# Prompt compression in plain fp32 between the fifth and sixth KV blocks, gate block in a corner of `extras`, local caches copied in eight pieces

## The chip, the cores and the metric

The program runs on one core of one Trainium2 chip. The metric is device microseconds of one execution of the program. Engines are PE (TensorE; PEld is its weight loading), DVE (VectorE), ACT (ScalarE), POOL (GpSimd) and SP (SyncE, which here only issues DMAs). Each has its own instruction stream, in order; they wait for one another by semaphores.

## The reference, cut to what matters

One step of a two-layer decoder for 512 prompt tokens and 8 x 8 sample tokens. The second layer's mixer is a sparse attention that projects queries, three K/V pairs and gates, compresses the first K/V pair into blocks, attends over three branches and merges them by the gates:

```python
z = h @ w_in
q = z[..., :qw]...; kv = z[..., qw:qw + kvw].reshape(B, T, 3, 2, NSA_KV, NSA_HD)
gates = jax.nn.sigmoid(z[..., qw + kvw:])...
# compress_blocks, for keys and for values: two halves of 16 tokens, 64 channels, 128 hidden units
for r in range(rc):
    hid = hid + jnp.einsum('bcpgd,pdf->bcgf', xc[:, r:r + nb] + pe[r][:, None, :], w1[r])
return jax.nn.gelu(hid) @ w2
...
new_win = buf[:, -wb:]     # sample: the last 512 rows of the window buffer and the 8 new ones
```

The prompt has 32 chunks of 16 tokens, so its compression is small; each of the 8 sample rows compresses 256 chunks later.

## The kernel before, in words

All weights are split: ACT copies a block of `ring` (four slots of 1 MB) rounded into `w_hi`, POOL subtracts it into `w_lo` (in place of the raw block), and PE forms hi x hi, hi x lo and lo x hi in three fast matmuls (type fp32r). SP loads the blocks, a slot ahead of PE by the ring; PE raises `blk_done` when it has left one. Six phases follow one another: `f0`, `even`, `f1`, `f2`, `odd`, `f3`; the `f` phases are feed-forward layers (22 in-blocks and 12 out-blocks each), `odd` is the attention above.

`odd` has 11 blocks in front of its attention: four of queries, six of K/V (c = 0 to 5, five token tiles each, L2080, with two key projections, L1762, after c = 2 and c = 4), and one of 48 gate columns. When PE has left all 11, the **prompt compression** runs: POOL loads `w2` (L743, L744); PE multiplies the positions by the raw `w1` (L2123, 32 matmuls of one column, plain fp32, two instructions each); PE turns the gate rows (L2128) and ACT copies them to `gates` (L961); ACT and DVE/POOL split `w1` (L1000, L1404, L748); DVE turns the chunks out of `ptile`, ACT and DVE split those (L967, L1383); PE forms the hidden layer by `hidden_phase` (L2111 to L2113: 8 phases of 12 fp32r matmuls, 128 columns each); then gelu and the second layer (L2143, L2147). SP has before that loaded `ptile`, `peT` (16 small DMAs, L631) and raw `w1` (8 DMAs each for keys and values, L639), and issues one copy of the window caches to their output (L642, 8064 KB from HBM to HBM).

Then comes **prompt attention**: 32 units of four heads, from scores (L2166) over a maximum on DVE (L1440), an exponential on ACT (L1021), a scaling with the gates on POOL (L800), transposes (L2195, L2189) and products (L2212, L2217) on PE. Its loops are written out by hand, two units ahead on each engine. Before its first scaling POOL's stream holds, in this order: after `q_free` 13 (the gates are copied) 8 DMAs of the sample's gates to a scratch tensor (L752), a wait until all have landed, 3 DMAs back (L755), then gathers of the sample's pages (L761). Sample decoding follows, whose hidden phases use the split `w1`.

Of the kernel before, what the change touches and what calls it, by code (L numbers as in the profile page):

```python
# [15 lines left out]
P = 128  # L16
# [29 lines left out]
WIN = 512  # L46
# [103 lines left out]
def bass_hybrid_trunk_step(nc, a, consts, cdram, outs):  # L150
# [6 lines left out]
    with ctx:  # L157
# [141 lines left out]
        def pieces(name, i):  # L299


            if name[0] != "f":
                return [(P, 0, RB if name == "even" or i < 10 else DK * 48)]
# [63 lines left out]
        w1_raw = [ring[:, s, :].rearrange("p (r k f) -> p r k f", r=2, k=8) for s in (3, 0)]  # L367
# [9 lines left out]
        sp3 = w_["sp"].rearrange("p (u n) -> p u n", u=3)  # L377
        pts = w_["pt"].rearrange("p (u n) -> p u n", u=2)
# [26 lines left out]
        ps_mx, ps_nb, ps_l, ps_cf = [s_["pst"][:, i * 16:(i + 1) * 16] for i in range(4)]  # L405
        kst = [extras[:, s, 0:5 * 256].rearrange("p (i n) -> p i n", i=5) for s in range(2)]
# [22 lines left out]
        pc_in = sem("pc_in")  # L429
        pe_in = sem("pe_in")  # L430
# [3 lines left out]
        w1_low = [sem("w1_low0"), sem("w1_low1")]  # L434
# [103 lines left out]
        def _(sp):  # L538
# [79 lines left out]
            for c in range(6):  # L618
                load_block(n0 + 4 + c, [kblock(w_in_odd, NH * HD + c * 256, 256, (n0 + 4 + c) % RING)])
            load_block(n0 + 10, [kblock(w_in_odd, NH * HD + 6 * 256, 48, (n0 + 10) % RING)])  # L620

            for c in range(2):
                sp.wait_ge(kv_out[c], 2 * 16)
            for q in range(4):
                sp.dma_start(ptile[q * 32:(q + 1) * 32, :],
                             cmp_p[0].rearrange("(c q p) k g d -> q c (p k g d)", q=4, p=4)[q]).then_inc(pc_in, 16)
            for q in range(4):
                for v in range(2):
                    for r in range(2):
# [3 lines left out]
                            .then_inc(pe_in, 16)  # L633
            for v in range(2):
                assert (n0 + 7 + v) % RING == (3, 0)[v]
                sp.wait_ge(blk_done, n0 + 7 + v + 1)
# [5 lines left out]
            sp.dma_start(win_s[:, 0:WIN - DT], cache_win[:, DT:WIN]).then_inc(win_out, 16)  # L642
            for c in range(2):
                sp.wait_ge(kv_out[c], 6 * 16)
            for b in range(DB):
# [26 lines left out]
            sp.wait_ge(win_out, 16)  # L672
# [4 lines left out]
        def _(pool):  # L677
            def low(name, i):

                s = (BLK0[name] + i) % RING  # L680
                pool.wait_ge(hi_ready, SPL0[name] + i + 1)
                for r, c0, c1 in pieces(name, i):
# [62 lines left out]
            pool.memset(w2k[:, 0, HD:P], 0.0).then_inc(zeroed, 1)  # L745
            pool.memset(w2k[:, 1, 0:HD], 0.0).then_inc(zeroed, 1)
            pool.wait_ge(w1_high, 2)
            pool.tensor_tensor(w1_lo[:, 1], w1_raw[1], w1_hi[:, 1].bitcast(F32), ALU.subtract).then_inc(w1_low[1], 1)  # L748
# [29 lines left out]
            pool.wait_ge(hb_ready, 1)  # L778
            pool.wait_ge(w1_high, 2)
            pool.wait_ge(w1_low[0], 1)  # L780
            pool.wait_ge(w1_low[1], 1)
            chunk_loads(0, 0)
            pool.wait_ge(blk_done, blk_pos["odd"] + 11)
            chunk_loads(0, 1)
# [29 lines left out]
            for n in range(NU):  # L814
# [3 lines left out]
                prompt_scale(n + 2, 0)  # L818

# [25 lines left out]
        def _(act):  # L845
# [5 lines left out]
            def high(name, i):  # L851

                n = BLK0[name] + i
                s = n % RING
                act.wait_ge(ring_full[s], full_at(n))
# [90 lines left out]
            for z in range(8):  # L946
                act.wait_ge(q_ready, z + 1)
                act.activation(hv(qT[:, z, :]), halves(z % 4), ACT.Copy, scale=C("qscale")[:, z:z + 1]).then_inc(q_free, 1)
                if z % 2 == 1:
                    high("odd", z // 2 + 3)  # L950
            for r in range(2):
                for i in range(2):
                    high("odd", 7 + 2 * r + i)
                for gp in range(2):
                    z = 8 + 2 * r + gp
                    act.wait_ge(q_ready, z + 1)
                    act.activation(hv(kT[:, r, gp, :]), halves(3), ACT.Copy).then_inc(q_free, 1)
            act.wait_ge(q_ready, 13)
            act.activation(hv(gate_rows[0:48]), halves(0)[0:48], ACT.Sigmoid).then_inc(g_rows, 1)
            act.wait_ge(gt_ready, 1)  # L960
            act.activation(gates[:, 0:TT, :], bank(2, TT * 48).rearrange("p (i n) -> p i n", i=TT), ACT.Copy)  # L961
            act.activation(gates[0:TS, TT, :], bank(2)[0:TS, TT * 48:(TT + 1) * 48], ACT.Copy).then_inc(q_free, 1)

# [1473 lines left out]
```

## Time and profile before

| | |
|---|---|
| runs, us | 3138.89, 3141.97, 3143.57; median 3141.97 |
| the profiled execution, us | 3144.69 |
| its span, first to last instruction, us | 3142.9 |
| busy, us (share of the span) | PE 2990.6 (95%), PEld 2582.5 (82%), DVE 1165.4 (37%), POOL 927.5 (30%), ACT 914.1 (29%) |
| mean granted PE clock | 0.975 |
| HBM read, written, MB | 326.57, 14.58 |

The profile is of one execution, and lies 2.7 us above the median. Times in it count from the span's start. A busy PE is not one at its peak; what a stretch is worth is read from the wait that ends last in it. A granted clock of 1.00 is 2.4 GHz, 0.50 is 1.2 GHz.

### The profile page before, as it was taken

The page shows a single profiled execution, that of the slowest core. Times are in us where ns is not written, and L with a number is a line of the kernel's source. Part 1 is how long each engine was busy: PE and PEld are TensorE (multiplying, and loading weights), DVE is VectorE, ACT ScalarE, POOL GpSimd, SP SyncE. Part 2 cuts the span into 40 slices and gives each one's busy share as a digit, 9 for nine tenths or more (in the row PEclk, how much of TensorE's full clock was granted, in tenths as well). Part 3 has the DMA queues.
Part 4 walks back from the last instruction along what each step waited for, and adds up shares of the span by engine and source line. Part 5 has one row for each costly group of instructions (what it writes and reads, how often), then busy time and mean ns, then how long its engine had stood idle before and what let it go on. Part 6 is the DMA issues. An engine that isn't in the chain of part 4 may idle for free.

```text
span 3142.9 us, 49613 instructions
## 1 busy us (share of the span) xinstructions
PE 2990.6 (95%) x21525; PEld 2582.5 (82%) x21525; DVE 1165.4 (37%) x2684; ACT 914.1 (29%) x1488; POOL 927.5 (30%) x486
## 2 busy tenths in 40 slices
PE   8999999999999999999995799999999997999998
PEld 8989977599898898997985458888788873798996
DVE  1111145411111411114101667777777762411123
ACT  2111121121111211111201555555555652221120
POOL 3333431133333333342412442112111111233331
PEclk9999999999999999999995899999999999999999
DMA  5223222232333222323343003555555562232231
GB/s 153 79 79 88 88 84 98 54 81 78 91 88 85 77 82 78 87 90 62 100 119 121 19 1 121 190 213 193 198 202 205 212 200 96 67 85 84 81 96 52
DMA packets 282897, 336.00 MB, mean 107 GB/s; under 512 B 47061, under 2 KB 233685, under 8 KB 264880
## 3 DMA queue, kind: packets, MB, share of 16 engines
q1 hardware_dynamic: 260008, 188.15, 20.9%
q0 software_dynamic: 21216, 139.89, 12.6%
q10 hardware_dynamic: 1456, 4.78, 0.4%
q8 instruction: 171, 2.80, 0.4%
q14 instruction: 46, 0.38, 0.0%
HBM read 326.57 MB, written 14.58 MB: 109 GB/s over the span
## 4 chain that ended last, share of the span: by engine, by line
PE 85%; DVE 7%; DMA 3%; ACT 2%; issue 1%; POOL 1%; DVEq 0%; ACTq 0%; PEldq 0%
PE psum L1762 35%; PE psum L1884 5%; PE psum L1885 5%; PE psum L1886 5%; PE psum L1943 4%; PE psum L2111 3%; PE psum L2080 3%; PE psum L2113 3%; PE psum L2112 3%; PE psum L2303 2%; DMA big<-in_cache_l_slc_kv,idx 2%; PE psum L1826 2%; PE psum L1822 2%; PE psum L2195 1%; PE psum L2283 1%
## 5 line engine op out<-in xcount | busy, mean ns | idle before, releaser
L683 POOL TENSOR_TENSOR w_lo<-ring,w_hi 128x2048 fp32r<-128x2048 f32 (+3 forms) x161 | 675.1, 4196 | 1271.0 <-ACT w_hi L857 1271.0
L1762 PE MATMUL psum<-x_hi,w_hi 128*128 128x288 f32 (+1 forms) x2704 | 580.5, 296 | 8.4 <-DVE h_both L1264 5.7
L1762 PE MATMUL psum<-x_hi,w_lo 128*128 128x288 f32 (+1 forms) x2704 | 579.8, 296 | 0.0
L1762 PE MATMUL psum<-x_lo,w_hi 128*128 128x288 f32 (+1 forms) x2704 | 579.4, 296 | 0.0
L1762 PEld LDWEIGHTS psum<-x_hi,w_hi 128*128 128x128 f32 (+1 forms) x2704 | 435.6, 189 | 11.1 <-issue 8.6
L1762 PEld LDWEIGHTS psum<-x_hi,w_lo 128*128 128x128 f32 (+1 forms) x2704 | 435.8, 189 | 0.2
L1762 PEld LDWEIGHTS psum<-x_lo,w_hi 128*128 128x128 f32 (+1 forms) x2704 | 435.6, 188 | 0.2
L857 ACT ACTIVATE w_hi<-ring 128x2048 fp32r<-128x2048 f32 (+3 forms) x161 | 281.6, 1755 | 453.7 <-DMA ring<-in_w_ffn_in 216.7
L1259 DVE TENSOR_TENSOR h_both<-act_tmp,psum 128x576 fp32r<-128x576 f32 x88 | 66.4, 754 | 877.0 <-ACT act_tmp L885 877.0
L2111 PE MATMUL psum<-ch_hi,w_hi 128*128 128x256 f32 (+1 forms) x1056 | 322.5, 305 | 15.5 <-DVE ch_lo L1383 15.5
L2113 PE MATMUL psum<-ch_hi,w_lo 128*128 128x256 f32 (+1 forms) x1056 | 304.1, 288 | 0.0
L885 ACT ACTIVATE act_tmp<-psum 128x576 f32<-128x576 f32 x88 | 57.3, 651 | 848.5 <-PE psum L1762 816.5
L2112 PE MATMUL psum<-ch_lo,w_hi 128*128 128x256 f32 (+1 forms) x1056 | 304.0, 288 | 0.0
L1884 PE MATMUL psum<-w_hi,h_both 128*128 128x512 f32 (+1 forms) x704 | 280.9, 399 | 0.0
L1885 PE MATMUL psum<-w_lo,h_both 128*128 128x512 f32 (+1 forms) x704 | 274.6, 390 | 0.0
L1886 PE MATMUL psum<-w_hi,h_both 128*128 128x512 f32 (+1 forms) x704 | 274.0, 389 | 0.0
L2111 PEld LDWEIGHTS psum<-ch_hi,w_hi 128*128 128x128 f32 x1056 | 207.0, 196 | 33.7 <-issue 18.9
L2112 PEld LDWEIGHTS psum<-ch_lo,w_hi 128*128 128x128 f32 x1056 | 207.6, 197 | 0.2
L2113 PEld LDWEIGHTS psum<-ch_hi,w_lo 128*128 128x128 f32 x1056 | 207.5, 196 | 0.0
L967 ACT ACTIVATE ch_hi<-w_room 128x512 fp32r<-128x512 f32 (+1 forms) x264 | 163.8, 622 | 149.7 <-DVE w_room L1542 135.0
L1542 DVE STREAM_TRANSPOSE w_room<-ring 128x512 f32<-128x512 f32 x256 | 180.4, 705 | 9.3 <-PE psum L2113 2.6
L1383 DVE TENSOR_TENSOR ch_lo<-w_room,ch_hi 128x512 fp32r<-128x512 f32 (+1 forms) x264 | 175.7, 667 | 3.3 <-ACT ch_hi L967 3.3
(276 smaller groups left out, 4018.2 us busy)
## 6 DMA issues: line engine op xcount, KB each, us to landing
ring<-in_w_ffn_in SPq DMA_DIRECT2D x168, 512.0 KB
ring<-in_w_ffn_out SPq DMA_DIRECT2D x32, 1024.0 KB
extras<-in_cache_l_win_kv SPq DMA_DIRECT2D x8, 1024.0 KB, 6.7
out<-in_cache_l_win_kv SPq DMA_DIRECT2D x1, 8064.0 KB
ring<-in_w_ffn_out SPq DMA_DIRECT2D x8, 768.0 KB
ring<-in_w_in_even SPq DMA_DIRECT2D x6, 1024.0 KB
ring<-in_w_in_odd SPq DMA_DIRECT2D x6, 1024.0 KB
ring<-in_w_ffn_out SPq DMA_DIRECT2D x8, 512.0 KB
```

The costliest lines, as they stand in the source:

```text
L683: ins = pool.tensor_tensor(w_lo[0:r, s, c0:c1], ring[0:r, s, c0:c1], w_hi[0:r, s, c0:c1].bitcast(F32), ALU.subtract)
L857: ins = act.activation(w_hi[0:r, s, c0:c1], ring[0:r, s, c0:c1], ACT.Copy)
L967: act.activation(ch_hi[:, u, :, 0:n], ch_raw[:, u, :, 0:n], ACT.Copy).then_inc(ch_high, 1)
L1383: dve.tensor_tensor(ch_lo[:, u, :, 0:n], ch_raw[:, u, :, 0:n], ch_hi[:, u, :, 0:n].bitcast(F32), ALU.subtract)\
L1542: dve.transpose(ch_raw[:, pl].rearrange("p k (t c) -> p t k c", t=2), chunk_pairs[G % 2][:, :, c0:c0 + 256].rearrange("p t (k c) -> p t k ...
L1762: last = pe.matmul(out[:, c], lhsT, rhs[:, c * TH:(c + 1) * TH], start=start, stop=stop)
L1884: pe.matmul(out, a, hi[0:n, kk, :], start=first, stop=False)
L1885: pe.matmul(out, a, lo[0:n, kk, :], start=False, stop=False)
L1886: last = pe.matmul(out, h_lo[0:n, k, tok(i)], hi[0:n, kk, :], start=False, stop=end)
L2111: pe.matmul(out, w1_hi[:, v, r, 2 * pl + dh, :], hi, start=pl + dh + r == 0, stop=False)
L2112: pe.matmul(out, w1_hi[:, v, r, 2 * pl + dh, :], lo, start=False, stop=False)
L2113: last = pe.matmul(out, w1_lo[:, v, r, 2 * pl + dh, :], hi, start=False, stop=pl + dh + r == 5)
```

## The change

- The prompt's compression leaves the place behind the gate block. PE does it in two parts, keys between the second and third token tile of c = 4 and values at the same place of c = 5 (`prompt_phases`): 16 one-column matmuls and 16 matmuls of 128 columns each, all in plain fp32 from the raw `w1` and unsplit chunks. ACT and DVE follow with `prompt_hidden`, `prompt_sum` and the gelus; the second layer stands between c = 5 and the gate block.
- `w1` raw lies in ring slots 2 and 3 instead of 3 and 0, so SP can load it after c = 2 and c = 3. The split of `w1`, which the sample still needs, moves into prompt attention in four parts: ACT after units 1 to 4, DVE after units 3 to 6. POOL takes no part of it any more.
- The gate block is loaded into a corner of `extras`, behind the fourth K/V block's load, with the 16 small `peT` loads ahead of the last two K/V blocks. `w2` is loaded by POOL after c = 3.
- Of the two first page gathers of compressed chunks, the second moves behind unit 10 of prompt attention.
- The window caches are copied in eight pieces, one behind each of the in-blocks 2 to 9 of `f1`.

```diff
-        w1_raw = [ring[:, s, :]... for s in (3, 0)]
+        w1_raw = [ring[:, s, :]... for s in (2, 3)]
...
+        ch_p = w_["sp"][:, 0:1024].rearrange("p (u k c) -> p u k c", u=4, k=8)
+        gate_w = extras[:, 0, 5 * 256:5 * 256 + DK * 48]
+        gate_hi = sb("gate_hi", [P, DK * 48], F32R, over="extras", skip=RB + 5 * 256)
+        gate_lo = sb("gate_lo", [P, DK * 48], F32R, over="extras", skip=5 * 256)
...
# SP
+                        if f == 1 and h == 0 and 2 <= j < 2 + DB:
+                            sp.dma_start(win_s[j - 2, 0:WIN - DT], cache_win[j - 2, DT:WIN]).then_inc(win_out, 16)
...
-            sp.dma_start(win_s[:, 0:WIN - DT], cache_win[:, DT:WIN]).then_inc(win_out, 16)
...
# POOL, in the loop over c
-            pool.wait_ge(blk_done, blk_pos["odd"] + ODD_SPLIT)
-            for g2 in range(2):
-                pool.dma_start(w2k[:, g2, g2 * HD:(g2 + 1) * HD], cmp_w2[0]).then_inc(n_in, 16)
-            pool.dma_start(w2v, cmp_w2[1]).then_inc(n_in, 16)
...
-            pool.tensor_tensor(w1_lo[:, 1], w1_raw[1], w1_hi[:, 1].bitcast(F32), ALU.subtract).then_inc(w1_low[1], 1)
+                if c == 3:
+                    pool.wait_ge(blk_done, blk_pos["odd"] + 8)
+                    for g2 in range(2):
+                        pool.dma_start(w2k[:, g2, g2 * HD:(g2 + 1) * HD], cmp_w2[0]).then_inc(n_in, 16)
+                    pool.dma_start(w2v, cmp_w2[1]).then_inc(n_in, 16)
...
+            pool.wait_ge(blk_done, blk_pos["odd"] + 11)
             chunk_loads(0, 0)
-            pool.wait_ge(blk_done, blk_pos["odd"] + 11)
-            chunk_loads(0, 1)
...
+                if n == 10:
+                    pool.wait_ge(w1_low, 4)
+                    chunk_loads(0, 1)
...
# ACT, prompt attention
+                if 1 <= n < 5:
+                    w1_high_part(n - 1)
...
# DVE, prompt attention
+                if 3 <= n < 7:
+                    w1_low_part(n - 3)
...
# PE
+            def prompt_phases(v):
+                if v == 0:
+                    pe.wait_ge(pe_in, 16 * 16)
+                pe.wait_ge(w1_in[v], 8 * 16)
+                pe.wait_ge(q_free, 10 + 2 * v)
+                for j in range(16):
+                    last = pe.matmul(bank(6 + v)[:, 500:501], w1_raw[v][:, j // 8, j % 8, :], a_["peT"]..., start=j == 0, stop=j == 15)
+                last.then_inc(hb_ready, 1)
+                for pl in range(4):
+                    pe.wait_ge(ch_turned, 4 * v + pl + 1)
+                    for dh in range(2):
+                        src = ch_p[:, pl].rearrange("p (g h) c -> p g h c", h=2)[:, :, dh]
+                        for r in range(2):
+                            last = pe.matmul(bank(6 + v)[:, r * 256:r * 256 + KV * 32], w1_raw[v][:, r, 2 * pl + dh, :], src, ...)
+                    last.then_inc(ch_used, 1)
...
                 for i in range(TT + 1):
+                    if c >= 4 and i == 2:
+                        prompt_phases(c - 4)
...
-            for i in range(XP):
-                pe.wait_ge(ch_low, i + 1)
-                if i % 4 == 0:
-                    pe.wait_ge(w1_low[i // 4], 1)
-                hidden_phase(i // 4, i % 4, 32)
```

PE's stream behind the gate block, before the change (`act_tmp` holds the positions, `ring` the raw `w1`, `stat` the gate rows, `ch_hi` and `ch_lo` the chunks; 93 more rows of the last kind follow):

```order
L1762 MATMUL psum<-x_lo,w_hi 48x288 x2
L1762 MATMUL psum<-x_hi,w_lo 48x288 x2
L2123 MATMUL psum<-act_tmp,ring 128x1 [waits q_ready,w1_in1,w1_in0,q_free,pe_in,n_in]
L2123 MATMUL psum<-act_tmp,ring 128x1 x31
L2128 MATMUL psum<-cst,stat 128x48 [waits g_rows]
L2128 MATMUL psum<-cst,stat 128x48 x3
L2128 MATMUL psum<-cst,stat 64x48
L2111 MATMUL psum<-ch_hi,w_hi 128x128 [waits ch_low,w1_low0,kv_sb,q_free]
L2112 MATMUL psum<-ch_lo,w_hi 128x128
L2113 MATMUL psum<-ch_hi,w_lo 128x128
```

The same work with the change, in the middle of c = 4 (`w_room` holds the unsplit chunks), and then the rows from the end of c = 5 to the first scores:

```order
L2133 MATMUL psum<-w_hi,x_lo 128x256
L2095 MATMUL psum<-act_tmp,ring 128x1 [waits q_free,w1_in0,pe_in]
L2095 MATMUL psum<-act_tmp,ring 128x1 x15
L2103 MATMUL psum<-w_room,ring 128x128 [waits ch_turned]
L2103 MATMUL psum<-w_room,ring 128x128 x3
...
L2133 MATMUL psum<-w_hi,x_hi 128x256
```

```order
L2154 MATMUL psum<-w_room 128x31 [waits kv_ready,n_in,zeroed,gel_ready]
L2154 MATMUL psum<-w_room 128x31 x3
L2158 MATMUL psum<-act_tmp,w_room 31x64 x4
L1794 MATMUL psum<-x_hi,gate_hi 48x288 [waits kv_sb,lo_ready]
...
L1794 MATMUL psum<-x_hi,gate_lo 48x288 x2
L2171 MATMUL psum<-cst,stat 128x48 [waits q_ready,g_rows]
L2171 MATMUL psum<-cst,stat 128x48 x3
L2171 MATMUL psum<-cst,stat 64x48
L2203 MATMUL psum<-big 128x128 [waits cv_sb,kv_sb,q_free]
```

Between the gate block and the scores only the turning of the gate rows is left; the compression stands inside the K/V blocks.

POOL's stream from the last K/V output to the first scaling, before:

```order
L744 DMA act_tmp<-in_cmp_w 128x64
L745 MEMSET w_room 128x64
L746 MEMSET w_room 128x64
L748 TENSOR_TENSOR w_lo<-ring,w_hi 128x2048 [waits w1_high]
L752 DMA gate_rows<-big 8x48x1 [waits q_free]
L752 DMA gate_rows<-big 8x48x1 x7
L755 DMA big<-gate_rows 128x8x1 [waits g_scr]
L755 DMA big<-gate_rows 128x8x1 x2
...
L761 DMA extras<-in_cache_l_slc_kv,idx 128x2048 [waits kv_out1,kv_out0]
L800 TENSOR_SCALAR w_room<-w_room,stat,big 128x128 [waits ps_coef]
```

And with the change:

```order
L749 DMA out<-big 128x4x256 [waits kv_sb]
L751 DMA out<-extras 8x8x256
L765 DMA gate_rows<-big 8x48x1 [waits q_free]
L765 DMA gate_rows<-big 8x48x1 x7
L768 DMA big<-gate_rows 128x8x1 [waits g_scr]
L768 DMA big<-gate_rows 128x8x1 x2
L774 DMA ring<-in_cache_l_cmp_kv,idxc 128x2048 [waits blk_done,idx_ready]
L774 DMA ring<-in_cache_l_cmp_kv,idxc 128x2048
L774 DMA extras<-in_cache_l_slc_kv,idx 128x2048 [waits kv_out1,kv_out0]
L808 TENSOR_SCALAR w_room<-w_room,stat,big 128x128 [waits ps_coef]
```

The `w2` loads and the subtraction are gone from here; the gates' way through the scratch tensor and three of five gathers still stand ahead of the first scaling.

## Rows read from the trace of the kernel before

**Rows 1.** The page, part 1: busy time, share of the span, instructions.

```profile
PE 2990.6 (95%) x21525; PEld 2582.5 (82%) x21525; DVE 1165.4 (37%) x2684; ACT 914.1 (29%) x1488; POOL 927.5 (30%) x486
```

**Rows 2.** The chain of waits from c = 4 on: start, length, what.

```profile
1596.22 14.63 PE psum L2080 x120
...
1624.95 14.64 PE psum L2080 x120
1639.88 6.51 PE psum L1762 x48
...
1647.87 24.47 DMA act_tmp<-in_cmp_w
1672.39 13.81 PE psum L2123 x64
...
1719.73 1.92 PE psum L2143 x8
...
1723.90 0.82 PE psum L2166 x4
...
1733.08 1.78 POOL w_room L800 x4
```

**Rows 3.** DMA issues: queue, operation, count, KB each, median us to landing where known.

```profile
out<-in_cache_l_win_kv SPq DMA_DIRECT2D x1, 8064.0 KB
ring<-in_cmp_w SPq DMA_DIRECT2D x16, 128.0 KB, 3.1
act_tmp<-in_cmp_w POOLq DMA_DIRECT2D x1, 32.0 KB, 24.5
```

**Rows 4.** SP's timeline between c = 3 and the window copy: start, length, DMAs.

```profile
1596.04 4.20 SPq L639 DMA_DIRECT2D ring<-in_cmp_w  x8
...
1628.58 0.79 SPq L642 DMA_DIRECT2D out<-in_cache_l_win_kv  x1
```

**Rows 5.** Windows: stretch, length, busy of PE, PEld, DVE, ACT, POOL, clock, DMA, GB/s.

```profile
708.00:714.00 6.00, 6.00 (x47) 6.00 (x46) 2.31 (x5) 2.46 (x2) 3.25 (x1) 1.00 0.64 175
714.00:721.00 7.00, 7.00 (x55) 7.00 (x54) 0.00 (x0) 0.00 (x0) 1.36 (x1) 1.00 0.01 2
...
1650.00:1670.00 20.00, 0.00 (x0) 0.00 (x0) 0.00 (x0) 0.00 (x0) 0.00 (x0) 0.52 0.51 218
1672.00:1686.00 14.00, 13.61 (x64) 13.61 (x64) 0.00 (x0) 0.00 (x0) 0.00 (x0) 0.50 0.21 76
1697.00:1716.00 19.00, 19.00 (x91) 19.00 (x91) 3.87 (x10) 1.83 (x5) 7.19 (x10) 0.50 0.24 2
...
1743.00:1757.00 14.00, 11.16 (x105) 7.14 (x101) 8.47 (x51) 8.61 (x38) 8.68 (x20) 1.00 0.00 1
```

**Rows 6.** PE's timeline, plain fp32 with 64 columns, at half and at full clock.

```profile
1725.27 3.68 PE L2175 MATMUL psum<-act_tmp,big 128*128 128x64 f32 x16
...
1757.90 2.00 PE L2175 MATMUL psum<-act_tmp,big 128*128 128x64 f32 x16
```

**Rows 7.** ACT's and DVE's timelines: sigmoid, gates, split of `w1`; idle before in brackets.

```profile
1646.41 0.64 ACT L959 ACTIVATE stat<-psum 48x576 f32<-48x576 f32 x1 [19.77 <-PE psum L1762]
...
1686.91 0.33 ACT L961 ACTIVATE big<-psum 128x192 f32<-128x192 f32 x1 [39.86 <-PE psum L2128]
...
1687.23 3.70 ACT L1000 ACTIVATE w_hi<-ring 128x2048 fp32r<-128x2048 f32 x2
...
1689.16 2.29 DVE L1404 TENSOR_TENSOR w_lo<-ring,w_hi 128x2048 fp32r<-128x2048 f32 x1 [41.17 <-ACT w_hi L1000]
```

**Rows 8.** POOL's timeline: the gates' way through the scratch tensor, and gathers.

```profile
1695.76 5.87 POOL L752 DMA_DIRECT2D gate_rows<-big  x8
1713.38 2.75 POOL L755 DMA_DIRECT2D big<-gate_rows  x3 [11.75 <-DMA gate_rows<-big]
1716.43 1.06 POOL L761 DMA_INDIRECT ring<-in_cache_l_cmp_kv,idxc  x1 [0.30 <-issue]
...
1719.08 0.94 POOL L761 DMA_INDIRECT ring<-in_cache_l_cmp_kv,idxc  x1 [0.30 <-issue]
```

More of the change, by code:

```diff
@@ L366, in bass_hybrid_trunk_step @@
         w1_lo = sb("w1_lo", [P, 2, 2, 8, HID], F32R, over="x_room", skip=4096)
-        w1_raw = [ring[:, s, :].rearrange("p (r k f) -> p r k f", r=2, k=8) for s in (3, 0)]
+        w1_raw = [ring[:, s, :].rearrange("p (r k f) -> p r k f", r=2, k=8) for s in (2, 3)]
         vc = x_["vc"].rearrange("p (i n) -> p i n", i=2)
@@ L854, in high @@
                 s = n % RING
+                if name == "odd" and i == 10:
+                    act.wait_ge(gate_in, 16)
+                    act.activation(gate_hi[:, :], gate_w, ACT.Copy).then_inc(hi_ready, 1)
+                    return
                 act.wait_ge(ring_full[s], full_at(n))
@@ L943, in _ @@
             norm(3, 4, four, after="odd")
[L946 to L962, printed above, removed]
             def high_phase(i, u, n):
@@ L2055, in _ @@
             pe.sem_inc(blk_done, 2)
+            def prompt_phases(v):
+                if v == 0:
+                    pe.wait_ge(pe_in, 16 * 16)
+                pe.wait_ge(w1_in[v], 8 * 16)
+                pe.wait_ge(q_free, 10 + 2 * v)
+                for j in range(16):
+                    last = pe.matmul(bank(6 + v)[:, 500:501], w1_raw[v][:, j // 8, j % 8, :], a_["peT"][:, v * 16 + j:v * 16 + j + 1],
+                                     start=j == 0, stop=j == 15)
+                last.then_inc(hb_ready, 1)
[3 more added lines that the diff above has]
+                        src = ch_p[:, pl].rearrange("p (g h) c -> p g h c", h=2)[:, :, dh]
+                        for r in range(2):
+                            last = pe.matmul(bank(6 + v)[:, r * 256:r * 256 + KV * 32], w1_raw[v][:, r, 2 * pl + dh, :], src,
+                                             start=pl + dh + r == 0, stop=pl + dh + r == 5)
+                    last.then_inc(ch_used, 1)
             for i in range(2, 4):
@@ L2086, in _ @@
                         pe.wait_ge(q_free, z)
+                        if z == 10:
+                            pe.wait_ge(hid_b, 1)
                         for k in range(DK):
@@ L2093, in _ @@
                 pe.sem_inc(blk_done, 1)
+            pe.wait_ge(gel_ready, 2)
+            pe.wait_ge(zeroed, 6)
+            pe.wait_ge(n_in, 4 * 16)
+            for gp in range(2):
+                for g2 in range(2):
+                    last = pe.matmul(bank(6)[:, gp * NBP:(gp + 1) * NBP], w2k[:, g2, :], hid_p[:, 0, 2 * gp + g2, 1:1 + NBP],
+                                     start=g2 == 0, stop=g2 == 1)
+            last.then_inc(cv_ready, 1)
+            for g in range(KV):
+                last = pe.matmul(bank(7)[0:NBP, g * HD:(g + 1) * HD], hid_p[:, 1, g, 1:1 + NBP], w2v, start=True, stop=True)
+            last.then_inc(cv_ready, 1)
             F = F0 + 10
-            hi, lo = by_k(F, DK, 48)
+            hi, lo = [v[:, :].rearrange("p (k n) -> p k n", k=DK) for v in (gate_hi, gate_lo)]
             pe.wait_ge(lo_ready, F + 1)
@@ L2102, in _ @@
             pe.sem_inc(blk_done, 1)
+            pe.wait_ge(g_rows, 1)
+            for i, (t0, n) in enumerate(TILES):
+                last = pe.transpose(bank(2)[0:n, i * 48:(i + 1) * 48], gate_rows[0:48, t0:t0 + n], ident[0:48, 0:48])
+            last.then_inc(gt_ready, 1)
+            pe.wait_ge(q_free, 13)
+            pe.wait_ge(kv_sb, 6)
             def hidden_phase(v, pl, n):
```

180 lines of the change are left out of this document (91 added, 89 removed).

## The prediction

> **What bounds the kernel now.** I read the page's first part, then the chain of waits around the place of the change, then the DMA issues, the windows, and the timelines of PE, ACT, DVE, POOL and SP. PE is busy for 95% of the span and no other engine for 40% [rows 1], so work on ACT, DVE or POOL counts only where PE waits for it. The reader should see in the chain [rows 2] the one stretch in which PE waits long: the gate block ends at 1639.88 + 6.51 = 1646.4, and POOL's first scaling of prompt attention starts at 1733.08, 86.7 us later. I split that stretch by the chain:
>
> - 24.5 us of it is a DMA, `w2` into `act_tmp` (1647.87 to 1672.3). It is 32 KB, while the 128 KB loads of `w1` land after 3.1 us [rows 3]. What stands beside it is the copy of 8064 KB, issued at 1628.58 [rows 4]; while PE does nothing at all, the DMA engines are at 0.51 and move 218 GB/s, and the wait ends when that copy does [rows 5].
> - 13.8 us is the 64 one-column instructions [rows 2], 216 ns each. The granted clock is 0.52 in the idle stretch and 0.50 in the window of these [rows 5], so PE wakes at 1.2 GHz and the row shows twice the price.
> - To 1696 the gate rows are copied (1686.91 + 0.33) and `w1` is split, with 3.70 us for two ACT instructions and 2.29 us for a DVE one [rows 7].
> - To 1719.73 the hidden phases run [rows 2]: 91 instructions in a window of 19 us that they fill, 209 ns each, at clock 0.50 [rows 5].
> - From 1719.73 the second layer, scores at 1723.90 and the first units' way to POOL, 9.2 us [rows 2].
>
> **The change part by part.** All sums are against the profiled execution, 3144.69 us; the median of the runs shown is 2.7 below it.
>
> *Compression inside c = 4 and c = 5.* PE's new work per half is 32 one-column instructions and 32 with 128 columns (plain fp32 takes two each). One column at 2.4 GHz: 216 / 2 = 108 ns. For 128 columns in plain fp32 the trace has no row. With 64 columns 16 take 2.00 us at full clock, 125 ns [rows 6]; 250 ns if the price grew with the columns. The nearest row is that of 64, and with 1 column or 64 it hardly moves, so I take 125: 32 x 0.108 + 32 x 0.125 = 7.5 us, **14.9** for both (22.9 at the upper end). Before it the two blocks take 14.63 and 14.64 us [rows 2], so these would show as two blocks of about 22.
>
> *The clock there.* PE was busy all of 1697 to 1716 with 128-column instructions and the clock stayed at 0.50; with larger work mixed in at 1743 to 1757 it is 1.00 though PE is less busy [rows 5]. So narrow work kept PE at 1.2 GHz in this trace, though it shows only that the clock did not rise, not that it falls. If it falls at once, the phases cost 14.9 more, and a token tile behind each at half clock (a fifth of 14.64) another 2 x 2.9, in all 20.7. Bounds 0 and 20.7; I take the middle, **+10**.
>
> The Trainium skill ("TensorE: Matmul & The Clock Gate", Part 1: The HAM clock gate) says that sustained matmul activity releases the throttle and idleness brings it back; by that rule PE, which does not idle here, would keep its clock, and the term would be nothing. The trace is against it so far as the busy 19 us at 0.50 go.
>
> *Loads.* Keys' `w1` may now be issued when c = 2 is left, at about 1581.6 (14.63 before 1596.22): 4.2 us of issue [rows 4] and 3.1 to land [rows 3] end near 1589, and PE wants it at 1602, two tiles into c = 4. Values' come a block later and are wanted in c = 5, after 1630. `w2` is issued after c = 3 and wanted only after c = 5, 45 us later, with no large copy beside it: the **24.5 goes** whole. The gate block and the 16 position loads go ahead, behind K/V blocks of 14.6 us each. All **0**; if that cover failed, one landing, about 3 us, each.
>
> *Second layer.* 1.92 us for 8 instructions at half clock [rows 2], and 8 more of the second matmul: 0.96 + 0.86 = **1.8** at full clock.
>
> *From the gate block to the gates.* Sigmoid 0.64 and copy 0.33 [rows 7], with five transposes between: **1.9**. What was behind it (13.8 of matvecs, splits, hidden phases) is gone.
>
> *What is late next: POOL.* Its stream holds, ahead of the first scaling, the sample's gates' trip through the scratch tensor: 8 DMAs from 1695.76, a wait until 1713.38 for their landing, 3 DMAs back, then three gathers, the last needed one over at 1719.08 + 0.94 [rows 8]: **24.3 us** from the copied gates on. Before, it lay under hidden phases that ended at about the same time. Now the scores come at once after the gates, and 9.2 us later the first scaling is ready, but POOL is not: the first scaling stands 24.3 behind the copied gates, and what is queued behind it, PE's transposes and products, waits. **+1** for transfers that share the DMA engines there (0 to 3).
>
> *Sum of the stretch.* 14.9 + 10 + 1.8 + 1.9 + 24.3 + 1 = 53.9, instead of 86.7: **-32.8**.
>
> *The moved split.* ACT's four parts (a quarter of 3.70, 0.93 each) and DVE's (half of 2.29, 1.15 each) now run in prompt attention's units 1 to 6, 8.3 us in all. There DVE, ACT and POOL each have 8.5 of 14 us busy and PE 11.2 [rows 5]: a chain of latencies, on which part of it shows. Bounds 0 and 8.3, middle **+4.5**. The moved gather, two issues of 1.3 us with their gaps on POOL [rows 8]: **+1** (0 to 2.7).
>
> *Window copies in `f1`.* A block of it loads until 713 or so, then the DMA engines stand at 0.01 for 7 us [rows 5]; a piece of 1008 KB at the 218 GB/s of the whole copy takes 4.6 us and fits. **0**; if the cover is gone, it is the third rival.
>
> In all -32.8 + 5.5 = **-27.3 us**: 3144.69 - 27.3 = 3117.4 for a like execution, and 3141.97 - 27.3 = 3114.7 for the median. I say **3115**.
>
> **The rivals.**
> 1. *The clock holds.* PE keeps 2.4 GHz in c = 4 and 5. For: it enters the phases busy, and 1743 to 1757 shows 1.00 with mixed work. Against: 19 busy us at 0.50 [rows 5]. The +10 falls: -37.3, about **3105**. This is what the skill's rule named above gives.
> 2. *The round trip doesn't show.* The 8 small writes land sooner than 17.6 us when POOL is not late and no splits run beside them, or scaling is reached within 9.2 of the scores. For: 128 KB lands in 3.1 us [rows 3]. Against: they landed that late at a DMA share of 0.24 and 2 GB/s [rows 5], so it is their count of tiny pieces. With 24.3 - 9.2 = 15.1 and the +1 less: -43.4, about **3099**.
> 3. *Slower: the pieces starve `f1`.* The pieces go through SP's queue ahead of the next weight load. The whole copy moved 8064 KB from 1628.58 to 1672 at a share of 0.51, about 8 of 16 engines, 23 KB per us and engine. On n engines a piece takes 1008 / (23 n): 2.7 us for 16, 5.4 for 8, 7.3 for 6; it decides where that passes the 7 idle us. On one engine it takes 43.8; with a block's own load of about 5 of the 6 us of the first window, and 13 for both windows together: 8 x (43.8 + 5 - 13) = +286, about **3400** with the -27.3. Against: the whole copy had half the engines. By the Trainium skill ("DMA: Bandwidth & Descriptors", Why a DMA increments its semaphore by 16 and not by 1) the number of engines follows from the two slowest dimensions, which would give a piece 16.
> 4. *Split and gathers lie on the prompt's path in full.* +11 instead of 5.5: -21.8, about **3120**.
>
> **How the numbers follow.** The forecast has 0.55, the rivals 0.25, 0.10, 0.03 and 0.07. The range takes in rivals 1, 2 in part and 4, the clock's upper bound (+10.7) and that of the 128-column price (+8, of which I allow half): **3094 to 3131**. A measurement of this kernel tells 0.2%, 6.3 us, from no change. All cases but the third rival are over 20 us faster; only several upper bounds together with a piece that just passes the idle time come near nothing: faster **0.93**, same **0.04**, slower **0.03**.
>
> **What would show it.** Right: no wait for `w2` ahead of the one-column matmuls; two blocks of 22 us or more in c = 4 and 5, with a granted clock under 1 in them; POOL idle for a landing of the gate rows just ahead of its first scaling, and PE idle some 15 us there; splits of `w1` in units 1 to 6; `f1` without new waits for its ring. Wrong: a first scaling 10 us after the gates, a wait of PE for `w1` or `w2` in c = 4 or ahead of the second layer, an `f1` that got longer, or units 1 to 6 over 11 us longer than before.

## The result, and the profile after

| | before | after |
|---|---|---|
| median of the runs side by side, us | 3142.19 (3138.89 to 3143.57) | 3116.51 (3112.99 to 3118.02) |
| ratio, 95% interval | | 0.9913 (0.9902 to 0.9925) |
| the profiled execution: own time, span | 3144.69, 3142.9 | 3112.99, 3111.2 |

The ratio makes 27.3 us less of 3142, with 23.6 and 30.8 as the ends of its interval; the two profiled executions lie 31.7 apart. When the changed kernel was measured again on another chip (last experiment) it gave 0.9894 (0.9878 to 0.991), 33 us less. The forecast was 3115, 27.3 less.

The page's first part of the kernel after, to compare with [rows 1]:

```profile
PE 2971.5 (96%) x21493; PEld 2561.9 (82%) x21493; DVE 1159.5 (37%) x2679; ACT 910.6 (29%) x1482; POOL 924.7 (30%) x485
```

PE is busy for 19 us less and the span is 32 shorter, so the rest was waiting. The chain of waits from c = 4 on, after, answers to [rows 2] (start, length, what):

```profile
1596.57 5.99 PE psum L2133 x48
1602.56 3.47 PE psum L2095 x32
1606.03 5.31 PE psum L2103 x32
1611.34 8.63 PE psum L2133 x72
...
1640.05 3.47 PE psum L2095 x32
1643.52 5.31 PE psum L2103 x32
1648.83 8.65 PE psum L2133 x72
...
1657.50 1.22 DVE big L1424
...
1659.96 1.08 PE psum L2154 x8
...
1661.82 7.78 PE psum L1794 x48
...
1676.62 12.09 DMA gate_rows<-big
...
1695.86 1.75 POOL w_room L808 x4
```

No wait for `w2` is left. The two halves of the compression are L2095 and L2103, in the middle of each block, and the longest thing between the gate block and the first scaling is now the landing of the gate rows. PE's waits from 1590 to 1700 (us, times, longest) and POOL's timeline say the same from both ends:

```profile
PE psum L2232 <- POOL w_room L808: 18.5, 1, 18.5
PE psum L2154 <- ACT w_room L974: 2.5, 1, 2.5
```

```profile
1671.56 5.79 POOL L765 DMA_DIRECT2D gate_rows<-big  x8 [10.72 <-ACT big L1014]
1689.17 2.75 POOL L768 DMA_DIRECT2D big<-gate_rows  x3 [11.82 <-DMA gate_rows<-big]
...
1694.87 0.94 POOL L774 DMA_INDIRECT extras<-in_cache_l_slc_kv,idx  x1 [0.30 <-issue]
1695.86 1.74 POOL L808 TENSOR_SCALAR w_room<-w_room,stat,big 128x128 f32<-128x128 f32 x4
```

The last scaling, in POOL's timelines of before and of after, dates the end of prompt attention:

```profile
1898.66 1.52 POOL L800 TENSOR_SCALAR w_room<-w_room,stat,big 128x512 f32<-128x512 f32 x2 [0.20 <-DVE stat L1450]
```

```profile
1865.73 1.52 POOL L808 TENSOR_SCALAR w_room<-w_room,stat,big 128x512 f32<-128x512 f32 x2 [0.20 <-DVE stat L1474]
```

With these marks the 31.7 us of the two profiled executions divide so (each from the starts above and in [rows 2]; a stretch's forecast is the sum of the prediction's terms that lie in it):

| stretch | before | after | moved | forecast |
|---|---|---|---|---|
| start to c = 4 | 1596.22 | 1596.57 | +0.35 | 0 |
| c = 4 to the end of the gate block | 50.17 | 73.03 | +22.9 | +26.7 |
| end of the gate block to the first scaling | 86.7 | 26.26 | -60.4 | -59.5 |
| first to the end of the last scaling | 167.1 | 171.4 | +4.3 | +5.5 |
| from there to the end | 1242.7 | 1243.9 | +1.2 | 0 |

In `f1`, where the pieces of the window copy run now, nothing shows. The window from 400 to 700 us holds the issues of all eight (length, then busy of PE, PEld, DVE, ACT, POOL, clock, DMA, GB/s); the DMA engines move more in it, and PE's 294.26 is the same figure as in that window before:

```profile
400.00:700.00 300.00, 294.26 (x1607) 231.11 (x1607) 129.48 (x219) 52.79 (x59) 76.31 (x28) 0.99 0.33 104
```

A piece landed 7.6 us after its issue (median of the eight); the forecast gave its copying 4.6. The trace's single DMA packets show the copying itself: each piece is 16 packets of 63 KB, up to 16 of them under way at once, and takes 3.2 to 4.5 us from the first packet's start to the last one's end. The whole copy of before is 128 such packets, never more than 9 at once, in 40.7 us. Nobody waits for a piece.

### The profile page after: what moved, and what is told of

Same layout as the page of the kernel before. It is cut to its first block, busy times and chain, and to the rows that moved or that the text cites. A ratio compares the mean times of both kernels' runs of the same rounds, so it can differ in the third digit from the quotient of the medians.

```text
span 3111.2 us, 49543 instructions
## 1 busy us (share of the span) xinstructions
PE 2971.5 (96%) x21493; PEld 2561.9 (82%) x21493; DVE 1159.5 (37%) x2679; ACT 910.6 (29%) x1482; POOL 924.7 (30%) x485
## 4 chain that ended last, share of the span: by engine, by line
PE 85%; DVE 7%; DMA 3%; ACT 2%; issue 2%; POOL 1%; DVEq 0%; ACTq 0%; POOLq 0%
PE psum L1794 35%; PE psum L1916 5%; PE psum L1917 5%; PE psum L1918 5%; PE psum L1975 5%; PE psum L2133 3%; PE psum L2183 3%; PE psum L2185 2%; PE psum L2184 2%; PE psum L2342 2%; DMA big<-in_cache_l_slc_kv,idx 2%; PE psum L1858 2%; PE psum L1854 2%; PE psum L2322 1%; PE psum L2232 1%
## 5 line engine op out<-in xcount | busy, mean ns | idle before, releaser
L697 POOL TENSOR_TENSOR w_lo<-ring,w_hi 128x2048 fp32r<-128x2048 f32 (+2 forms) x160 | 673.9, 4214 | 1274.2 <-ACT w_hi L872 1274.1
L1794 PE MATMUL psum<-x_hi,w_hi 128*128 128x288 f32 x2688 | 577.0, 296 | 8.1 <-DVE h_both L1286 5.7
L1794 PE MATMUL psum<-x_hi,w_lo 128*128 128x288 f32 x2688 | 576.1, 296 | 0.0
L1794 PE MATMUL psum<-x_lo,w_hi 128*128 128x288 f32 x2688 | 576.1, 296 | 0.0
L1794 PEld LDWEIGHTS psum<-x_hi,w_hi 128*128 128x128 f32 x2688 | 433.6, 189 | 10.5 <-issue 8.1
L1794 PEld LDWEIGHTS psum<-x_hi,w_lo 128*128 128x128 f32 x2688 | 433.9, 189 | 0.0
L1794 PEld LDWEIGHTS psum<-x_lo,w_hi 128*128 128x128 f32 x2688 | 433.7, 189 | 0.0
L2183 PE MATMUL psum<-ch_hi,w_hi 128*128 128x256 f32 x1024 | 308.9, 302 | 6.1 <-issue 3.3
L2185 PE MATMUL psum<-ch_hi,w_lo 128*128 128x256 f32 x1024 | 290.5, 284 | 0.0
L2184 PE MATMUL psum<-ch_lo,w_hi 128*128 128x256 f32 x1024 | 290.4, 284 | 0.0
```

The costliest lines, as they stand in the source:

```text
L697: ins = pool.tensor_tensor(w_lo[0:r, s, c0:c1], ring[0:r, s, c0:c1], w_hi[0:r, s, c0:c1].bitcast(F32), ALU.subtract)
L1794: last = pe.matmul(out[:, c], lhsT, rhs[:, c * TH:(c + 1) * TH], start=start, stop=stop)
L2183: pe.matmul(out, w1_hi[:, v, r, 2 * pl + dh, :], hi, start=pl + dh + r == 0, stop=False)
L2184: pe.matmul(out, w1_hi[:, v, r, 2 * pl + dh, :], lo, start=False, stop=False)
L2185: last = pe.matmul(out, w1_lo[:, v, r, 2 * pl + dh, :], hi, start=False, stop=pl + dh + r == 5)
```

## The experiments

All ratios are to the kernel before on the same chip. The numbers that each text expects refer to the ratio 0.9913. The first four kernels ran on one chip, the next four on a second and the last two on a third, and the change itself gave 0.9913 and 0.9894 on two chips, 6 us apart; a difference of two ratios from different chips is no surer than that. Single executions scatter too: from the end of the last scaling on, the sample's part takes 1242.0 us in split_first and 1251.1 in layer2_late, with the same code. So what an edit of the prompt gives is read in the trace up to the last scaling, and the ratio is given beside it.

| kernel | median, us | ratio, 95% interval |
|---|---|---|
| pieces_only | 3123.00 | 0.9934 (0.992 to 0.9947) |
| whole_copy | 3114.59 | 0.9907 (0.9893 to 0.992) |
| trip_on_sp | 3097.80 | 0.9856 (0.9843 to 0.9869) |
| layer2_late | 3108.01 | 0.988 (0.9865 to 0.9895) |
| spread | 3114.30 | 0.9907 (0.9891 to 0.9923) |
| split_first | 3111.24 | 0.9902 (0.9887 to 0.9916) |
| sp_and_layer2 | 3098.07 | 0.9857 (0.9842 to 0.9872) |
| sp_layer2_split_late | 3088.20 | 0.9823 (0.981 to 0.9835) |
| sp_split_late | 3093.35 | 0.984 (0.9825 to 0.9854) |
| change_again | 3109.13 | 0.9894 (0.9878 to 0.991) |

### Which part of the change gained: the copy or the compression

**pieces_only**: the kernel before with the window copy in eight pieces in `f1`.

```diff
+                        if f == 1 and h == 0 and 2 <= j < 2 + DB:
+                            sp.dma_start(win_s[j - 2, 0:WIN - DT], cache_win[j - 2, DT:WIN]).then_inc(win_out, 16)
...
-            sp.dma_start(win_s[:, 0:WIN - DT], cache_win[:, DT:WIN]).then_inc(win_out, 16)
```

> The kernel before with one edit: the window caches are copied in eight pieces in f1; the compression stays behind the gate block. Theory A (the 24.5 us wait for w2 and the half clock after it come from the whole copy): w2 lands in a few us, so the 24.5 goes, and the 64 one-column instructions take 6.9 instead of 13.8 at full clock: -31, 3111, and down to -43, 3099, if the hidden phases keep the full clock too. The wait for act_tmp<-in_cmp_w is under 5 us. By A this edit alone gives as much as the whole change, and moving the compression adds nothing or costs. Rival B (the place and form of the compression is what gained): the wait shrinks but the splits, the hidden phases at half clock and the gates' trip keep the stretch long: at most -12, 3130. Rival C (w2 is late for another reason): 3142, wait unchanged.

Its chain, and three windows of it:

```profile
1647.51 3.34 DMA act_tmp<-in_cmp_w
1650.89 13.82 PE psum L2124 x64
...
1711.58 1.76 POOL w_room L801 x4
```

```profile
1646.10:1650.80 4.70, 0.00 (x0) 0.00 (x0) 1.43 (x4) 0.60 (x1) 1.89 (x5) 0.93 0.70 244
1650.00:1650.80 0.80, 0.00 (x0) 0.00 (x0) 0.00 (x0) 0.00 (x0) 0.00 (x0) 0.57 0.00 0
1651.00:1664.60 13.60, 13.60 (x64) 13.60 (x64) 0.00 (x0) 0.00 (x0) 0.00 (x0) 0.50 0.01 1
```

That the copy made `w2` late is shown: 24.47 [rows 2] became 3.34, and the first scaling comes 21.5 us earlier. But theory A's clock was wrong. PE stood idle for only 4.9 us here (1639.52 + 6.51 to 1650.89), at 0.93, and the one-column work behind it ran at 0.50 all the same, 13.82 us as before: in the gap the clock was 1.00 to 1650.0 and 0.57 in the last 0.8 us. So behind the short gap PE worked at half clock as behind the long one, and the edit is worth 0.66% (21 us), between theory A's 31 to 43 and rival B's 12. Whether the gap or the one-column work keeps the clock there these rows don't tell; below, in spread, the same kind of work reached 0.50 behind a wait of only 0.4 us.

**whole_copy**: the changed kernel with the copy whole again, behind the `w1` loads.

```diff
-                        if f == 1 and h == 0 and 2 <= j < 2 + DB:
-                            sp.dma_start(win_s[j - 2, 0:WIN - DT], cache_win[j - 2, DT:WIN]).then_inc(win_out, 16)
...
+            sp.dma_start(win_s[:, 0:WIN - DT], cache_win[:, DT:WIN]).then_inc(win_out, 16)
             for c in range(2):
                 sp.wait_ge(kv_out[c], 6 * 16)
             sp.wait_ge(blk_done, n0 + 11)
```

> The changed kernel with the whole window copy back at its old place behind the w1 loads; the compression stays in c = 4 and 5. Theory A (the copy only hurts what waits for a DMA beside it; w2 is wanted some 15 us after the copy's end now): the copy runs from about 1600 to 1645, nothing waits for it, within 4 us of the changed kernel's 3116.5. Rival B (the copy takes its 20 us from whatever loads stand beside it: w2, the K/V outputs that SP and POOL wait for, the gates' trip): 3125 to 3140, with a wait of PE for n_in ahead of the second layer or a later landing of gate_rows.

Its DMA issues, and the start of the second layer and of the first scaling in its chain:

```profile
out<-in_cache_l_win_kv SPq DMA_DIRECT2D x1, 8064.0 KB
...
act_tmp<-in_cmp_w POOLq DMA_DIRECT2D x1, 32.0 KB, 17.5
```

```profile
1660.36 1.08 PE psum L2153 x8
...
1695.44 1.75 POOL w_room L807 x4
```

Theory A. `w2` lands late again, after 17.5 us instead of 2.0, but it is issued some 50 us before PE wants it: the second layer starts at 1660.36 (1659.96 in the change), the first scaling at 1695.44 (1695.86). The two parts do not add: the copy's pieces alone give 21 us, the compression's place alone 29, both together 27 to 33. Each removes the same wait, so beside the moved compression the pieces are worth nothing that these runs can tell. The move itself has three parts that no run takes apart: `w2` issued early, plain fp32 in place of the split phases, and the place inside the blocks.

### What stands in the new gap

**trip_on_sp**: POOL no longer issues the gates' way through the scratch tensor; SP does, behind the first window loads.

```diff
-            for i in range(DB):
-                pool.dma_start(gscr[i].rearrange("c t -> t c"), gates[i * DT:(i + 1) * DT, TT, :]).then_inc(g_scr, 16)
-            pool.wait_ge(g_scr, 16 * DB)
-            for r in range(3):
-                pool.dma_start(gr[:, :, r], gscr.rearrange("b (r u) t -> r (u t) b", r=3)[r]).then_inc(gr_in, 16)
...
+                if b == 0:
+                    sp.wait_ge(q_free, 13)
+                    for i in range(DB):
+                        sp.dma_start(gscr[i].rearrange("c t -> t c"), gates[i * DT:(i + 1) * DT, TT, :]).then_inc(g_scr, 16)
+                    sp.wait_ge(g_scr, 16 * DB)
+                    for r in range(3):
+                        sp.dma_start(gr[:, :, r], gscr.rearrange("b (r u) t -> r (u t) b", r=3)[r]).then_inc(gr_in, 16)
```

> The changed kernel with the gates' trip through the scratch tensor issued by SP, behind the first window loads, instead of by POOL ahead of the first scaling. Theory A (POOL's wait for the landing is what holds the first scaling): it follows the scores by about 9 us, as before the change: 24.3 - 9.2 = 15 us less, 3101; PE's idle before its first transposes falls from 18.5 to about 3. Rival B (something else stands right behind, gathers on POOL, page indices, or a PE that stays at half clock once it gets work earlier): 3107 to 3113. Rival C (the time moves to the end of prompt attention or to the sample's start): 3116.

POOL's and SP's timelines:

```profile
1672.05 0.94 POOL L776 DMA_INDIRECT extras<-in_cache_l_slc_kv,idx  x1 [0.31 <-issue]
1676.40 1.75 POOL L810 TENSOR_SCALAR w_room<-w_room,stat,big 128x128 f32<-128x128 f32 x4 [3.41 <-DVE stat L1476]
```

```profile
1669.18 21.77 SPq L671 DMA_DIRECT2D gate_rows<-big  x8
1699.93 3.66 SPq L674 DMA_DIRECT2D big<-gate_rows  x3
```

Theory A, with 17 us instead of 15. POOL now waits for DVE, 3.41 us, not for a landing; from the end of the gate block to the first scaling it takes 8.9 us (1667.48 to 1676.40) instead of 26.26. PE's longest wait for POOL there is 1.9 us instead of 18.5. On SP the trip lasts longer, to 1703.6, and nobody waits for that either. In the ratio the edit is worth 18 us against 0.9913 and 12 against 0.9894.

**layer2_late**: the second layer stands behind the gate block.

```diff
-            pe.wait_ge(gel_ready, 2)
...
             F = F0 + 10
...
             pe.sem_inc(blk_done, 1)
+            pe.wait_ge(gel_ready, 2)
...
             pe.wait_ge(g_rows, 1)
```

> The changed kernel with the prompt's second layer behind the gate block instead of ahead of it. Theory A: PE no longer stands 2.5 us for DVE and ACT after c = 5, and the gate block does not lose 1.3 us to a clock that fell in that wait: the gates are copied 3.8 us earlier and all that follows them too, 3112.7; the gate block takes 6.5 and follows c = 5 at once. Rival B (the copies of the second layer's results on DVE now stand in front of the first maxima, and the clock falls later instead): 3115 to 3118.

Its chain:

```profile
1656.68 6.54 PE psum L1794 x48
1663.52 1.05 PE psum L2163 x8
...
1671.36 10.09 DMA gate_rows<-big
...
1688.59 1.75 POOL w_room L808 x4
```

The gate block follows c = 5 (which ends at 1656.39) after 0.3 us and takes 6.54 instead of 7.78, as theory A had it. From the end of c = 5 to the first scaling it takes 32.2 us, against 38.4 in the change; 4.2 of these 6.2 are explained, and 2.0 are the landing, 10.09 instead of 12.09, which varied from 10.1 to 12.1 among the kernels that make the trip on POOL. The ratio, 0.988, is 10 us below 0.9913, more than theory A's 3.8, but its interval overlaps that of the change's other measurement, 0.9894. The clock did not fall in the wait itself, as the text above has it: in the change it is 1.00 in the 2.5 us, 0.84 in the second layer and 0.82 in the gate block behind it:

```profile
1661.80:1669.60 7.80, 7.79 (x49) 6.61 (x48) 1.12 (x4) 0.00 (x0) 0.00 (x0) 0.82 0.10 31
```

**sp_and_layer2**: both edits in one.

> The changed kernel with both edits that helped: the gates' trip issued by SP, and the second layer behind the gate block. Theory A (the two lie one behind the other on the path, so they add, the first with 17.3 us in the trace, the second with the 4.2 that are PE's idle and the slower gate block, not the landing's 2): 21 below the changed kernel, a ratio to before of about 0.9845, first scaling about 9 us after the gate block. Rival B (with the trip gone the second layer and its copies on DVE stand between the gates and the first maxima, at half clock): 17, as the trip alone, 0.986.

Rival B: the ratio is that of the trip alone. PE's timeline shows why. The 16 instructions of the first bias work take, in this kernel and in trip_on_sp:

```profile
1667.03 3.67 PE L2214 MATMUL psum<-act_tmp,big 128*128 128x64 f32 x16
```

```profile
1670.26 2.00 PE L2214 MATMUL psum<-act_tmp,big 128*128 128x64 f32 x16 [0.34 <-DVE stat L1466]
```

With the second layer's narrow work put between the gate block and the scores, PE enters prompt attention at half clock. From the end of c = 5 to the first scaling the gain is 1.8 us (19.25 against 21.04), and prompt attention takes 172.5 instead of 171.4. While the trip held up the first scaling, that loss had been hidden.

### The clock inside the compression

**spread**: one-column work ahead of the block's first token tile, one plane ahead of each later tile.

```diff
-                    if c >= 4 and i == 2:
-                        prompt_phases(c - 4)
+                    if c >= 4 and i == 0:
+                        prompt_vec(c - 4)
+                    if c >= 4 and i > 0:
+                        prompt_phase(c - 4, [i - 1])
```

> The changed kernel with the compression's pieces spread through c = 4 and 5: the 16 one-column matmuls ahead of the block's first token tile, one plane (4 matmuls of 128 columns) ahead of each later tile. Theory A (the 128-column plain fp32 work loses 1.8 us a block because the granted clock falls to a mean of 0.67 inside it, once it has lasted; short pieces between token tiles keep 1.00): the 32 instructions take 3.5 instead of 5.3 us, both blocks together 3.7 less, 3.7 less at the first scaling. Rival B (the clock falls in any such piece, or 166 ns is the price of this shape): the same 5.3 or more, 0. Rival C (the matvecs ahead of the block wait for w1 or the bias's bank, or the hidden layer's sum comes late for the key projections): slower by 2 to 6.

First three windows of the changed kernel, one-column and 128-column work in c = 4 and the middle of the latter; then spread's chain and three windows of it, the first tile of c = 4 and of c = 5 behind the one-column work, and the other tiles of c = 5 with the planes between them:

```profile
1602.60:1606.00 3.40, 3.40 (x32) 3.40 (x32) 0.00 (x0) 0.00 (x0) 3.40 (x6) 1.00 0.24 59
1606.10:1611.30 5.20, 5.20 (x34) 5.20 (x34) 1.34 (x3) 0.00 (x0) 0.00 (x0) 0.67 0.04 9
1607.00:1610.00 3.00, 3.00 (x16) 3.00 (x15) 0.89 (x2) 0.00 (x0) 0.00 (x0) 0.50 0.00 0
```

```profile
1595.95 5.49 PE psum L2095 x32
1601.44 4.34 PE psum L2138 x24
1605.78 0.89 PE psum L2106 x8
...
1635.47 4.17 PE psum L2095 x32
1639.65 5.33 PE psum L2138 x24
```

```profile
1601.40:1605.70 4.30, 4.30 (x26) 4.30 (x26) 0.00 (x0) 0.00 (x0) 3.88 (x6) 0.65 0.34 92
...
1639.70:1645.00 5.30, 5.30 (x26) 5.30 (x27) 0.00 (x0) 0.00 (x0) 0.00 (x0) 0.50 0.00 0
1645.00:1660.20 15.20, 15.20 (x128) 15.07 (x127) 0.00 (x0) 2.11 (x4) 0.00 (x0) 0.99 0.01 1
```

The clock did fall in the change, in the second part of each half and without any idle time: 0.50 from 1607 to 1610, 0.67 over the 128-column work, 1.00 before and after. Where it falls isn't fixed: in trip_on_sp, which has the same stream up to there, the one-column work of c = 4 already took 4.71 us. Theory A is right on that work. Between token tiles a plane's 8 instructions take 0.89 us, 111 ns each, at full clock, instead of the 166 of the change (5.31 / 32). But the one-column work at the head of the block, behind a wait of 0.4 or 0.8 us, ran at a falling clock (5.49 and 4.17 us instead of 3.47) and left it low for the tile behind it (4.34 and 5.33 instead of 2.87). In this execution the planes won 3.3 us (2 x 5.31 against seven planes of 0.89 and one of 1.13) and the head of the blocks lost 6.6, and the first scaling is 3.2 us later than in the change (1699.05), not 3.7 earlier. That is the size rival C gave, but the clock did it and not the waits. The execution lies 6.8 us above the kernel's median, and over all runs the ratio, 0.9907, is that of the change.

### Where prompt attention's 4.3 us come from

**split_first**: the parts of `w1`'s split ahead of unit 0's loop, on ACT and on DVE.

```diff
-                if 1 <= n < 5:
-                    w1_high_part(n - 1)
...
+            for p in range(4):
+                w1_high_part(p)
             for n in range(NU):
...
-                if 3 <= n < 7:
-                    w1_low_part(n - 3)
...
+            for p in range(4):
+                w1_low_part(p)
             for n in range(NU):
```

> The changed kernel with the four parts of w1's split on ACT and DVE ahead of prompt attention's unit 0 loop, in the 18 us in which PE and POOL stand in the gates' trip, instead of in units 1 to 6. Theory A (the +4.3 us by which prompt attention, first to last scaling, is longer than before, 171.4 against 167.1, is the split on its chain): 167.1 again and the first scaling not later, 4.3 less in all. Rival B (the 4.3 are the two gathers on POOL at unit 10): 171, 0 change. Rival C (the split delays the units' first exponentials past the trip's end): first scaling later by some us.

POOL's last scaling in its timeline:

```profile
1862.30 1.52 POOL L808 TENSOR_SCALAR w_room<-w_room,stat,big 128x512 f32<-128x512 f32 x2 [0.20 <-DVE stat L1474]
```

The first scaling is not later (1695.56), and from it to the end of the last takes 168.3 us. So 3.1 of the 4.3 are the split by this one pair of executions. What the 1.2 that stay are isn't shown: among the kernels with the split in units 1 to 6 the same stretch took from 170.9 us (layer2_late) to 173.2 (spread), so the moved gathers fit, but so does scatter. In the total this is inside the interval.

**sp_layer2_split_late**: sp_and_layer2 with the split in units 18 to 23, where PE is the bound.

```diff
-                if 1 <= n < 5:
-                    w1_high_part(n - 1)
+                if 18 <= n < 22:
+                    w1_high_part(n - 18)
...
-                if 3 <= n < 7:
-                    w1_low_part(n - 3)
+                if 20 <= n < 24:
+                    w1_low_part(n - 20)
...
-                if n == 10:
+                if n == 25:
```

> As sp_and_layer2, with w1's split in prompt attention's units 18 to 23 (after them) instead of 1 to 6, and the moved gather behind unit 25. Theory A (the split costs 4.3 in the first units because there PE has idle time and ACT, DVE and POOL form the chain, while from the middle on PE is busy 20 of 20 us and hides it): prompt attention from first to last scaling 167 instead of 171.4, ratio to before lower by 0.0014 than sp_and_layer2. Rival B (the split costs the same wherever it stands): no difference. Rival C (the chunks gathered later hold up the sample's first hidden phases): slower at the sample's start by a few us.

A window with the split in it, first of the change, then of this kernel, where ACT's parts now run from 1767 to 1784:

```profile
1710.00:1730.00 20.00, 11.89 (x104) 8.03 (x100) 15.36 (x57) 10.54 (x39) 10.24 (x15) 0.99 0.01 1
```

```profile
1760.00:1780.00 20.00, 20.00 (x134) 10.14 (x132) 12.93 (x45) 14.81 (x40) 9.85 (x14) 1.00 0.01 1
```

In the change DVE is the busiest engine there and PE stands idle for 8 us; here PE is busy all through. From the first to the end of the last scaling it takes 167.8 us, 4.8 less than in sp_and_layer2, with the moved gather's share in it. The medians of the two, on one chip, lie 9.9 us apart, twice what the trace and theory A account for; what the rest is no run shows. With the trip this is the best kernel of the study, 0.9823: it beats both the kernel before and the change, whose intervals lie clear of it.

**sp_split_late** is the same with the second layer in its place ahead of the gate block, and **change_again** the changed kernel on the same chip.

> The changed kernel with the gates' trip on SP and w1's split in units 18 to 23, the second layer left ahead of the gate block. Theory A (the later second layer only moves half-clock work behind the gates, where the first maxima are late instead, so beside the trip on SP it is worth nothing): the ratio of sp_layer2_split_late, 0.9823, within 0.001; scores' first bias work (16 instructions) at full clock, 2.0 us, instead of 3.7. Rival B (both are worth their own share): 0.9835 to 0.984.

> The changed kernel itself, unedited, on the chip of the run above, for a direct comparison. Ratio 0.9913 within its interval; the run above 1.0 to 0.8% below it: the trip (17 us) and the split (4.3).

The late split pays without the later second layer too: 167.9 us of prompt attention, against 171.8 in change_again. These two are on one chip, and together the trip and the split end the last scaling 20.0 us earlier (1845.24 against 1865.24), near the 17 + 4.3 of the text. But the medians lie only 15.8 us apart, a ratio lower by 0.0054 and not by 0.008 to 0.010: in these two executions the sample's part takes 1248.7 us here and 1242.1 in change_again. (The text's own 21.3 us are only 0.0068 of the time.) And change_again itself missed: 0.9913 lies just outside its interval.

The ratio 0.984 is rival B's number, while the bias work took 2.01 us, as theory A had it. Between 0.984 and 0.9823 the intervals overlap, so whether the later second layer is worth anything beside the trip on SP stays open; the profiled executions put it at 0.6 us before the split moved.

## Why the prediction was right

- **What bounds and where the gain lies: right.** The stretch of 86.7 us is now 26.3, and the copy as the cause of the 24.5 is shown by pieces_only. That the wait ended with the copy can't be read from the two windows in [rows 5], but it did: in the kernel before the DMA share is 0.61 from 1660 to 1666 and 0.15 from 1670 to 1672.
- **One-column work: right in size.** 108 ns was forecast, 3.47 / 32 = 108 measured.
- **128 columns: right to an eighth.** 125 was taken from the row of 64 columns; at full clock it is 111. The price doesn't grow with the columns up to here, so the upper end of 250 was far off.
- **The clock term was mis-sized.** +10 was taken between 0 and 20.7; what the clock took is 2 x (5.31 - 32 x 0.111) = 3.5. It fell, but for about 3 us in each half, and it was back for the next token tile (8.63 for 72 instructions, as 120 in 14.63 before). The Trainium skill ("TensorE: Matmul & The Clock Gate", Part 1: The HAM clock gate), by whose rule the first rival had the clock hold, is nearer than the forecast's middle; but the row at 0.67, in a window that PE fills, isn't what "activity releases the throttle" leads one to expect.
- **A wait was left out.** From c = 5 to the second layer PE waits 2.5 us: DVE copies the block's result (L1424) before it adds the hidden layer's halves, and ACT's gelu comes behind; and the gate block behind it takes 7.78 instead of 6.51. The forecast had 0 for both. These 3.8 make up for part of the clock term: +26.7 forecast, +22.9 measured. The second layer itself was right, 1.86 against 1.8, though its 0.86 for the second matmul stands in no row: those 8 instructions took 1.01 at half clock before.
- **What is late next: right.** The trip is the 18.5 us in which PE waits; 1.9 + 24.3 + 1 = 27.2 was forecast from the end of the gate block on, 26.3 measured, and trip_on_sp takes 17 of it away. The second rival is out: POOL waits 11.82 us for the landing, as long as before (11.75) though it is early and no splits run beside it.
- **Loads at nothing: right, with more room than was said.** whole_copy shows that `w2` may take 17.5 us to land.
- **The moved split and gathers: right.** +5.5 against 4.3; split_first puts 3.1 on the split and leaves 1.2, which scatter can hide. The fourth rival, 11, is out.
- **Pieces that starve `f1`: out.** PE's busy time in the window that holds them is unchanged. The sixteen packets that a piece has under way at once fit the sixteen engines that the prediction held against this rival, and the nine of the whole copy its "about 8". A piece's landing, 7.6 us, even passes the 7 idle us at which the rival was to begin, and still no wait appears; fewer engines were not tried.

The forecast met the median in part by luck. Two sizes that were off, the clock (6.5 too much) and the wait ahead of the second layer (3.8 left out), had opposite signs. And the sums belong to the profiled executions, where the gain was 31.7 us, 4.4 more than forecast; the ratio's 27.3 is the same figure by chance, and on another chip it was 33. Its reading of the change as a whole missed one thing: it counted the lost wait to the compression's new place and the copy's pieces together, and didn't ask what each would give alone. Once the compression had moved, no run shows a gain from the pieces.

## What to carry to other kernels

When two edits remove the same wait, their gains don't add: run each alone before both are kept. When work that covered a slow chain of small DMAs goes away, put that chain on a queue in which nothing urgent stands behind it; here that was worth 17 us up to the first scaling, and 12 to 18 in the ratio. Extra work on ACT or DVE cost 3 to 5 us here in units where PE idles, and under 1 us where PE is busy all through (167.8 us of prompt attention against 167.1 before the change).

## What the runs showed of the hardware

- A gap of 4.9 us (clock 0.93 in it) was enough for the 64 one-column instructions behind it to run at 0.50, as after a gap of 26 us.
- The granted clock fell to a mean of 0.67 in 5.2 us that PE filled with plain fp32 of 128 columns, behind 3.4 us of one-column work at 1.00 (it was 0.50 for 3 us of it), and was 1.00 again in the tile behind. With 0.89 us of it between token tiles it stayed at 0.99 to 1.00.
- Plain fp32 instructions of 1, 64 and 128 columns take 108, 125 and 111 ns at full clock: hardly a difference.
- Eight DMAs of 1.5 KB on POOL's queue took 10.1 to 12.1 us from the last issue to the last landing; a load of 32 KB took 2.0 with no large copy beside it, and 17.5 and 24.5 beside a copy of 8064 KB from HBM to HBM.
- That copy moved as 128 packets of 63 KB, at most 9 under way at once, in 40.7 us; cut along its first dimension into eight pieces, each piece had up to 16 under way and took 3.2 to 4.5 us.
